# Two transfers of a gated tile on the queue of another engine: a conformer and attention block on one Trainium2 core

## The chip, the cores and the metric

The kernel runs on one core of a Trainium2 chip. A core has TensorE (PE in the rows: matrix products, with weight loads as PEld), VectorE (DVE), ScalarE (ACT), GpSimd (POOL) and SyncE (SP); 16 DMA engines move data between the device's memory and the core's. The metric is the device time of one execution in microseconds. TensorE's clock has two levels, 1.2 and 2.4 GHz; a granted clock of 0.50 in the rows is the lower, 1.00 the upper.

## The reference, cut to what matters

A two-layer transformer block on 512 latent and 256 context tokens of 1024 features. The change lies in the first layer's mixer, a conformer convolution that runs over the context tokens and then over the latent tokens:

```python
def conformer_conv(h, w_pw1, b_pw1, w_dw, b_dw, ln_g, ln_b, w_pw2, b_pw2):
    u = h @ w_pw1 + b_pw1
    a, g = jnp.split(u, 2, axis=-1)
    u = a * jax.nn.sigmoid(g)               # the gate
    u = depthwise_conv(u, w_dw) + b_dw      # 31 taps along the tokens
    u = jax.nn.silu(layer_norm(u, ln_g, ln_b))
    return u @ w_pw2 + b_pw2
```

Around it stand a modulation (shift, scale and gate from a condition vector times a large matrix, `mod_w`), RMS norms, a gated feed-forward with a three-tap convolution, and in the second layer a neighbourhood attention, its output matrix and a second feed-forward. All inputs are float32.

## The kernel before, in words

Features lie on the 128 partitions, tokens along the columns. Every weight block of 128 x 1024 is loaded as float32 into one of four buffers (`w_raw`), ScalarE rounds it to a high part (`hi_of`, L815), GpSimd subtracts that from the raw block to get the low part (`lo_of`, L657), and TensorE sums three products per tile: high x high, high x low, low x high (L1655 to L1657). Each engine runs its own program in order, tied to the others by semaphores only; the order is written out by hand.

The convolution's first matrix takes 16 steps, n = 0 to 7 for the context and n = 8 to 15 for the latent tokens. Step n makes 128 features:

- TensorE (`pw1_step`, L1630) makes the products of the value half into bank 0 and of the gate half into bank 1, then the depthwise matmuls of the step before (`convolve(n - 1)`, L1625). In between and behind stand products with blocks of `mod_w` (`ada_products`, L1599). The depthwise matmuls of step 15 come later, in the second matrix.
- ScalarE (`glu_step`, L881) makes the first high part for step n + 2 when the value half is done, the sigmoid of the gate half (L891) when that is done, then `extra` (tiles of the latent input chain in steps 2 to 6; in step 2 first a square root), the second high part, and the convolution's output of step n - 2 (`convolved`, L878). In the program behind step 10 stand the squares of the context's layer norm (L903), and ahead of step 11 the copy of a row of modulation sums (`ada_rows`, L868), for which TensorE waits before its products with the next chunk of `mod_w` (L1594).
- VectorE (`gated`, L1340) multiplies value and sigmoid into the tile U, and later adds those taps of the convolution that TensorE doesn't (`conv_taps`, L1316: 7 per context step, 15 per latent step).
- SyncE (`spread_u`, L537) waits for the gate, writes U to the device's memory (L544), issues the two weight loads of step n + 3 (`step_loads`, L559, L506), waits until the write has landed, and issues four reads (L554) that bring U back as R: four copies, each shifted by one column, on 32 partitions each, from which a depthwise matmul takes four taps at once. In the last step the reads come ahead of the weight loads. Ahead of `spread_u` and at its end it issues loads of `mod_w` blocks (`ada_load`, L530), 512 KB each, when TensorE has used the block whose buffer they take. `ADA_AT` (L146) spreads them: two in the middle of each even context step, in the latent steps two in the middle of each and two more at the end of each even one.

A weight load waits until GpSimd has made the low part of the block that its buffer held (`w_lo`), which is the block of two steps earlier. The write of U waits for the reads of two steps earlier; the depthwise matmuls of step n wait for its four reads (`r_in`), its diagonal weights (`wd_rdy`) and the output of step n - 2 (`conv`).

All of SyncE's loads go through one queue (q1), ScalarE's through another (q10). ScalarE issues a few loads itself: constants at the start, and 12 `mod_w` blocks in the second matrix (L928).

Of the kernel before, what the change touches and what calls it, by code (L numbers as in the profile page):

```python
# [15 lines left out]
GROUPS, SHIFTS = 8, 4  # L16
PE_GROUPS = {"lat": 4, "ctx": 6}
DVE_TAP0 = SHIFTS * min(PE_GROUPS.values())
BLK32 = P // SHIFTS
# [55 lines left out]
def build(nc, shapes, rows_of, x_t, ctx_t, mod_w, mod_rows, cond_row, cv_w_pw1, cv_w_pw2, na_w_qk, na_w_v, na_w_o, ffn_w_up, ffn_w_down,  # L75
# [3 lines left out]
    KD = D // P  # L79
# [65 lines left out]
    STEPS = 2 * KD  # L145
    ADA_AT = [(0, 2, 0), (0, 0, 0)] * (KD // 2) + [(2, 0, 2), (2, 0, 0)] * (KD // 2)  # L146
    ada_from = []
# [17 lines left out]
    with stack:  # L165
# [3 lines left out]
        def sem(name):  # L169
            return stack.enter_context(nc.semaphore(name))  # L170
# [52 lines left out]
        UW = {s: N[s] + 32 for s in N}  # L223
        RW = {s: N[s] + 28 for s in N}
        V, U, R, Yb, Ghi, Glo = {}, {}, {}, {}, {}, {}
# [24 lines left out]
        with ExitStack() as g:  # L250
# [36 lines left out]
        u_dram = {s: [nc.dram_tensor(f"u_{s}_{i}", (P, UW[s]), F32, kind="Internal").ap() for i in range(2)]  # L287
                  for s in N}
# [5 lines left out]
        u_out = sem("u_out")  # L294
        r_in = {s: [sem(f"r_in_{s}{i}") for i in range(2)] for s in N}
# [3 lines left out]
        conv_pe = sem("conv_pe")  # L299
# [23 lines left out]
        glu = sem("glu")  # L323
# [34 lines left out]
        def vcol(name, i):  # L358

            return vec[:, ds(at[name] + i, 1)]  # L360
# [84 lines left out]
        def side_of(n):  # L445

            return CTX if n < KD else LAT
# [15 lines left out]
        def pw1_of(n):  # L463

            return phases["pw1c" if n < KD else "pw1l"], n % KD // 2, 2 * (n % 2)
# [27 lines left out]
        def _(sp):  # L493
            def load(ph, it, j, first):
                s = ph.slot(j)
                if first and j < ph.ring:
                    if ph.user0[s]:
                        who, n = ph.user0[s]
                        sp.wait_ge(w_lo if who == "lo" else blk, n)
                elif ph.split:  # L500
                    sp.wait_ge(w_lo, it * ph.per + (ph.spl0 + j - ph.ring + 1))
                else:
                    sp.wait_ge(blk, it * ph.per + (ph.blk0 + j - ph.ring + 1))
                kt = ph.kts[j]
                cols = kt * (ph.width if ph.split else P * KD // kt)
                sp.dma_start(raw[s][:, 0:cols], ph.src(it, j)).then_inc(w_in[s], 16)  # L506
# [13 lines left out]
            def ada_load(b):  # L520

                s = b % ADA_RING
                if ADA_RING <= b < CHUNK_BLOCKS:
                    sp.dma_start(first_room(b), mod_w[b * P:(b + 1) * P, :]).then_inc(first_in[b - ADA_RING], 16)
                    return
                if b >= CHUNK_BLOCKS + ADA_RING:
                    sp.wait_ge(ada_blk, b - ADA_RING + 1)
                elif b >= CHUNK_BLOCKS:
                    sp.wait_ge(ada_blk, b - CHUNK_BLOCKS + 1)
                sp.dma_start(ada_raw[s][:, :], mod_w[b * P:(b + 1) * P, :]).then_inc(ada_in[s], 16)  # L530

            def ada_loads(lists):
                for b in range(*lists):
                    if b + ADA_RING < CHUNKS * CHUNK_BLOCKS:
                        ada_load(b + ADA_RING)

            def spread_u(n):  # L537

                side, s, m = side_of(n), n % 2, n % KD
                uw, rw = UW[side], RW[side]  # L540
                sp.wait_ge(glu, n + 1)
                if m >= 2:
                    sp.wait_ge(r_in[side][s], 64 * (m // 2))
                sp.dma_start(u_dram[side][s][:, :], U[side][s][:, :]).then_inc(u_out, 16)  # L544
                if n < STEPS - 1:
                    step_loads(n + 3)
                sp.wait_ge(u_out, 16 * (n + 1))
                if n >= 2:
                    sp.wait_ge(conv_pe, n - 1)
                for i in range(SHIFTS):  # L550
                    d = u_dram[side][s]
                    src = bass.AP(tensor=d.tensor, offset=d.offset + i, ap=[[uw, BLK32], [BLK32 * uw, SHIFTS], [1, rw]])
                    dst = R[side][s][BLK32 * i:BLK32 * (i + 1), :].rearrange("p (j n) -> p j n", n=rw)
                    sp.dma_start(dst, src).then_inc(r_in[side][s], 16)  # L554
                if n == STEPS - 1:
                    step_loads(n + 3)
                ada_loads(ada_from[n][2])

            def step_loads(n):  # L559

                for half in range(2):
                    if n < STEPS:
                        ph = phases["pw1c" if n < KD else "pw1l"]
                        load(ph, n % KD // 2, 2 * (n % 2) + half, n % KD < 2)
                    else:
                        t = 2 * (n - STEPS) + half
                        load(phases["pw2c"], t // 4, t % 4, t < RING)
# [9 lines left out]
            for n in range(STEPS):  # L577
                for half in range(2):
                    ada_loads(ada_from[n][half])
                spread_u(n)  # L580
            step_loads(STEPS + 3)
            seconds = [phases["pw2l"], phases["up0c"]]
            for t in range(2 * KD):
                ph = seconds[t // KD]
# [213 lines left out]
        def _(act):  # L798
# [18 lines left out]
            def hi_ahead(ph, it, j, last):  # L817
                nj, nit, nph = j + ph.ring, it, ph
                if nj >= ph.per:
                    nj -= ph.per  # L820
                    if last:
                        nph, nit = following.get(ph.name), 0
                        if nph is None or not nph.split or nj >= nph.ring:
                            return
                        hi_of(nph, 0, nj, True)
                        return
                    nit = it + 1
                hi_of(nph, nit, nj, False)
# [41 lines left out]
            def convolved(n):  # L870
# [5 lines left out]
                else:  # L876
                    act.wait_ge(conv_pe, n + 1)
                act.activation(V[side][:, m * w:(m + 1) * w], CONV[n % 2][:, 0:w], ACT.Identity,  # L878
                               bias=vcol("cv_b_dw", m)).then_inc(conv, 1)

            def glu_step(n, extra=None):  # L881

                ph, it, j = pw1_of(n)
                w, m = N[side_of(n)], n % KD
                last = it == ph.iters - 1
                act.wait_ge(blk, ph.blk0 + it * ph.per + j + 1)
                hi_ahead(ph, it, j, last)
                act.wait_ge(blk, ph.blk0 + it * ph.per + j + 2)
                if n:
                    act.wait_ge(glu, n)  # L890
                act.activation(glu_s[:, 0:w], bank[1][:, 0:w], ACT.Sigmoid,  # L891
                               bias=vcol("cv_b_pw1", KD + m)).then_inc(sig, 1)
                if extra:
                    extra()
                hi_ahead(ph, it, j + 1, last)
                if n >= 2:
                    convolved(n - 2)

# [172 lines left out]
            ph = phases["v"]  # L1071
# [30 lines left out]
            ph = phases["kq"]  # L1102
# [64 lines left out]
            for it in (ph.iters - 2, ph.iters - 1):  # L1167
                last = it == ph.iters - 1
# [1032 lines left out]
```

## Time and profile before

| | us |
|---|---|
| runs | 1706.21, 1707.32, 1698.0 (median 1706.21) |
| profiled execution | 1699.19 |
| its span, first to last instruction | 1697.4 |
| TensorE busy | 1606.5 (95%) |
| TensorE weight loads busy | 1283.3 (76%) |
| VectorE busy | 737.4 (43%) |
| ScalarE busy | 734.3 (43%) |
| GpSimd busy | 822.1 (48%) |
| steps 0 to 15 | about 45 to 290 us of the span |

Matmuls overlap, so TensorE's busy share is not its share of peak. The chain of work that ended last is TensorE for 79% of the span, VectorE for 7%, issue for 5%, DMA and GpSimd for 3% each. An engine's idle time matters where another engine waits for it.

### The profile page before, as it was taken

Reading aid. Unit: us, or ns where it says so; the run is one execution under the profiler, and the core shown is the slowest. Engines: PE = TensorE matmul, PEld = TensorE weight load, DVE = VectorE, ACT = ScalarE, POOL = GpSimd, SP = SyncE. Lnnn points to the kernel's source line nnn. Section 1 sums busy time; section 2 is a strip of 40 time slices with the busy share of each in tenths; the row PEclk is TensorE's granted clock in tenths of the full one; section 3 lists DMA queues with packets and bytes.
Section 4 is the critical chain, followed back from the end, with each engine's and each line's share of the span. In section 5 each row is a group of like instructions: output and inputs, shape, how many; then the busy total and the mean of one; then the engine's idle time right before and its main releaser. Section 6 shows DMA issues by size and latency. Waiting matters only on the chain.

```text
span 1697.4 us, 25340 instructions
## 1 busy us (share of the span) xinstructions
PE 1606.5 (95%) x9293; PEld 1283.3 (76%) x9293; DVE 737.4 (43%) x1384; ACT 734.3 (43%) x1093; POOL 822.1 (48%) x444
## 2 busy tenths in 40 slices
PE   6789999999999999999999999999996999999996
PEld 2676656769998888888888687777774888888885
DVE  3574796664457444344442714454333433333002
ACT  3431343555765555454322425454453544443221
POOL 1453334558788744444445543242524344444553
PEclk8899999999999999999999999999997999999998
DMA  9677777455565523232774231111112233233321
GB/s 385 205 211 215 208 216 215 137 186 179 180 188 151 152 93 99 87 99 83 284 267 160 83 102 45 48 39 56 45 36 77 65 97 98 88 98 93 100 80 49
DMA packets 71651, 224.82 MB, mean 132 GB/s; under 512 B 8080, under 2 KB 15760, under 8 KB 71312
## 3 DMA queue, kind: packets, MB, share of 16 engines
q1 hardware_dynamic: 68832, 215.72, 40.9%
q10 hardware_dynamic: 2736, 7.95, 1.3%
q8 instruction: 58, 0.95, 0.2%
q14 instruction: 25, 0.20, 0.0%
HBM read 218.13 MB, written 5.51 MB: 132 GB/s over the span
## 4 chain that ended last, share of the span: by engine, by line
PE 79%; DVE 7%; issue 5%; DMA 3%; POOL 3%; ACT 2%; SPq 1%; DVEq 0%; ACTq 0%; POOLq 0%
PE bank L1657 20%; PE bank L1655 20%; PE bank L1656 20%; PE bank L1625 2%; POOL bias L753 2%; PE bank L1975 2%; DVE bank L1316 1%; PE bank L1977 1%; DVE x_lat L1223 1%; PE bank L1976 1%; PE bank L2048 1%; PE bank L2058 1%; PE bank L1599 1%; DMA squares_lat<-in_mod_w 1%; PE bank L1818 1%
## 5 line engine op out<-in xcount | busy, mean ns | idle before, releaser
L657 POOL TENSOR_TENSOR w_lo<-w_raw,w_hi 128x1024 fp32r<-128x1024 f32 (+1 forms) x288 | 686.4, 2389 | 718.1 <-ACT w_hi L815 718.0
L815 ACT ACTIVATE w_hi<-w_raw 128x1024 fp32r<-128x1024 f32 (+1 forms) x288 | 298.8, 1038 | 239.7 <-PE bank L1657 189.7
L1657 PE MATMUL bank<-h_hi_lat,w_lo 128*128 128x512 f32 x856 | 336.9, 394 | 0.0
L1655 PE MATMUL bank<-h_hi_lat,w_hi 128*128 128x512 f32 x856 | 335.8, 392 | 0.6 <-DVE u_lat L1340 0.6
L1656 PE MATMUL bank<-h_lo_lat,w_hi 128*128 128x512 f32 x856 | 335.3, 392 | 0.0
L1655 PEld LDWEIGHTS bank<-h_hi_lat,w_hi 128*128 128x128 f32 x856 | 160.7, 188 | 49.3 <-issue 11.3
L1656 PEld LDWEIGHTS bank<-h_lo_lat,w_hi 128*128 128x128 f32 x856 | 160.7, 188 | 36.4
L1657 PEld LDWEIGHTS bank<-h_hi_lat,w_lo 128*128 128x128 f32 x856 | 160.9, 188 | 33.0
L1655 PE MATMUL bank<-h_hi_ctx,w_hi 128*128 128x256 f32 x544 | 157.2, 289 | 11.1 <-DVE h_lo_ctx L1247 7.3
L1657 PE MATMUL bank<-h_hi_ctx,w_lo 128*128 128x256 f32 x544 | 153.6, 282 | 0.0
L1656 PE MATMUL bank<-h_lo_ctx,w_hi 128*128 128x256 f32 x544 | 153.6, 282 | 0.0
L1657 PE MATMUL bank<-g_hi,w_lo 128*128 128x512 f32 x352 | 138.7, 394 | 0.0
L1656 PE MATMUL bank<-g_lo,w_hi 128*128 128x512 f32 x352 | 138.0, 392 | 0.0
L1655 PE MATMUL bank<-g_hi,w_hi 128*128 128x512 f32 x352 | 136.6, 388 | 0.0
L1452 DVE SCALAR_TENSOR_TENSOR bank<-gate_in,vectors,bank 128x512 f32<-128x512 f32 (+1 forms) x66 | 44.0, 667 | 188.3 <-ACT bank L980 187.9
L1655 PEld LDWEIGHTS bank<-h_hi_ctx,w_hi 128*128 128x128 f32 x544 | 104.0, 191 | 18.7 <-issue 9.8
L1460 DVE TENSOR_TENSOR bank<-gate,bank 128x512 f32<-128x512 f32 (+1 forms) x66 | 40.1, 607 | 155.1 <-ACT gate L988 155.1
L1656 PEld LDWEIGHTS bank<-h_lo_ctx,w_hi 128*128 128x128 f32 x544 | 104.1, 191 | 0.7 <-issue 0.7
L1657 PEld LDWEIGHTS bank<-h_hi_ctx,w_lo 128*128 128x128 f32 x544 | 104.2, 192 | 0.0
L683 POOL TENSOR_TENSOR feature_sum_lat<-feature_sum_lat,sq 128x512 f32<-128x512 f32 x32 | 41.7, 1302 | 117.6 <-ACT sq L950 117.6
L1207 DVE RECIPROCAL root<-root 128x128 f32<-128x128 f32 x6 | 5.7, 953 | 189.7 <-ACT root L839 189.7
L1656 PEld LDWEIGHTS bank<-g_lo,w_hi 128*128 128x128 f32 x352 | 66.1, 188 | 15.5
(224 smaller groups left out, 2708.1 us busy)
## 6 DMA issues: line engine op xcount, KB each, us to landing
w_raw<-in_ffn_w_up SPq DMA_DIRECT2D x132, 512.0 KB, 3.5
w_raw<-in_cv_w_pw SPq DMA_DIRECT2D x48, 512.0 KB, 5.6
w_raw<-in_ffn_w_down SPq DMA_DIRECT2D x48, 448.0 KB, 3.4
ada_raw<-in_mod_w SPq DMA_DIRECT2D x40, 512.0 KB, 6.9
mod_rows<-in_mod_rows SPq DMA_DIRECT2D x32, 512.0 KB, 5.8
w_raw<-in_ffn_w_down SPq DMA_DIRECT2D x24, 512.0 KB, 3.6
shifted_lat<-u_lat SPq DMA_DIRECT2D x32, 270.0 KB, 6.6
w_raw<-in_na_w_qk SPq DMA_DIRECT2D x16, 512.0 KB, 4.0
```

What stands on the lines that cost most here:

```text
L657: pool.tensor_tensor(wlo[s][:, 0:kt * P], raw[s][:, 0:kt * P], whi[s][:, 0:kt * P].bitcast(F32), ALU.subtract).then_inc(w_lo, 1)
L683: pool.tensor_tensor(acc[side][:, :], acc[side][:, :], src, ALU.add).then_inc(done, 1)
L753: ins = pool.tensor_tensor(bias[hp][:, n * 512:n * 512 + 256].rearrange("p (j k) -> p j k", k=NA_KH), rel, mk, ALU.add)
L815: act.activation(whi[s][:, 0:kt * P], raw[s][:, 0:kt * P], ACT.Copy).then_inc(w_hi, 1)
L1223: dve.tensor_tensor(xk, xk, ch.Y[:, ds(t * (2 * n) + j * n, n)], ALU.add).then_inc(x_up, 1)
L1452: dve.scalar_tensor_tensor(tp, g_in[:, 0:n], vcol("ffn_w_dw", m + layer * 3 * KF), tp, ALU.mult, ALU.add).then_inc(tap, 1)
L1460: dve.tensor_tensor(tp, g_out, bank[2 * p + 1][:, 0:n], ALU.mult).then_inc(prod, 1)
L1625: ins = pe.matmul(CONV[n % 2][BLK32 * j:BLK32 * (j + 1), 0:w], diag_w[s][:, c:c + BLK32], R[side][s][:, j * rw + SHIFTS * g:j * rw + SHIFT ...
L1655: pe.matmul(b, whi[s][:, w], hi[:, a], start=(first and k == 0), stop=False)
L1656: pe.matmul(b, whi[s][:, w], lo[:, a], start=False, stop=False)
L1657: ins = pe.matmul(b, wlo[s][:, w], hi[:, a], start=False, stop=(last and k == kts - 1))
L1975: pe.matmul(b, whi[s][:, w], hi[:, a], start=(k == 0), stop=False)
```

## The change

The write of U and its four shifted reads are issued by ScalarE, in two functions called from `glu_step`; SyncE keeps the loads of weights and of modulation blocks. In ScalarE's program the write (with its wait for the gate) stands right behind the sigmoid, the reads (with their wait for the landing) behind the second high part, and `extra` behind the reads. SyncE's program per step is the modulation blocks and the weight loads of step n + 3. The waits for `r_in`, `u_out` and `conv_pe` are the same, on the other engine.

```diff
 @@ SyncE
-            def spread_u(n):
-                sp.wait_ge(glu, n + 1)
-                if m >= 2:
-                    sp.wait_ge(r_in[side][s], 64 * (m // 2))
-                sp.dma_start(u_dram[side][s][:, :], U[side][s][:, :]).then_inc(u_out, 16)
-                if n < STEPS - 1:
-                    step_loads(n + 3)
-                sp.wait_ge(u_out, 16 * (n + 1))
...
-                    sp.dma_start(dst, src).then_inc(r_in[side][s], 16)
-                if n == STEPS - 1:
-                    step_loads(n + 3)
-                ada_loads(ada_from[n][2])
...
             for n in range(STEPS):
                 for half in range(2):
                     ada_loads(ada_from[n][half])
-                spread_u(n)
+                step_loads(n + 3)
+                ada_loads(ada_from[n][2])
 @@ ScalarE
+            def store_u(n):
+                side, s, m = side_of(n), n % 2, n % KD
+                act.wait_ge(glu, n + 1)
+                if m >= 2:
+                    act.wait_ge(r_in[side][s], 64 * (m // 2))
+                act.dma_start(u_dram[side][s][:, :], U[side][s][:, :]).then_inc(u_out, 16)
+
+            def shifted_u(n):
+                side, s = side_of(n), n % 2
+                uw, rw = UW[side], RW[side]
+                act.wait_ge(u_out, 16 * (n + 1))
+                if n >= 2:
+                    act.wait_ge(conv_pe, n - 1)
+                for i in range(SHIFTS):
...
+                    act.dma_start(dst, src).then_inc(r_in[side][s], 16)
...
             def glu_step(n, extra=None):
...
                 act.activation(glu_s[:, 0:w], bank[1][:, 0:w], ACT.Sigmoid,
                                bias=vcol("cv_b_pw1", KD + m)).then_inc(sig, 1)
+                store_u(n)
+                hi_ahead(ph, it, j + 1, last)
+                shifted_u(n)
                 if extra:
                     extra()
-                hi_ahead(ph, it, j + 1, last)
                 if n >= 2:
                     convolved(n - 2)
```

## Rows read from the trace of the kernel before

**Rows 1.** Busy by stretch: TensorE, weight loads, VectorE, ScalarE, GpSimd, clock, DMA share, GB/s.
```profile
45.00:150.00 105.00, 88.94 (x822) 68.55 (x819) 62.56 (x87) 39.18 (x54) 50.24 (x26) 0.92 0.67 192
150.00:290.00 140.00, 134.76 (x803) 83.98 (x802) 102.27 (x153) 45.79 (x64) 53.04 (x31) 1.00 0.80 230
```

**Rows 2.** TensorE's timeline: start, us, line, operation, tiles, count, [idle before <- releaser].
```profile
84.18 4.84 PE L1625 MATMUL bank<-shifted_ctx,diag_w 128*32 128x256 f32 x48 [4.60 <-DMA shifted_ctx<-u_ctx]
...
106.99 2.80 PE L1625 MATMUL bank<-shifted_ctx,diag_w 128*32 128x256 f32 x48 [2.89 <-issue]
...
129.04 4.48 PE L1625 MATMUL bank<-shifted_ctx,diag_w 128*32 128x256 f32 x48 [3.97 <-issue]
...
281.33 7.07 PE L1625 MATMUL bank<-shifted_lat,diag_w 128*32 128x512 f32 x64 [2.83 <-issue]
```

**Rows 3.** Busy by stretch, behind the first of these stalls (columns as in rows 1).
```profile
84.00:86.00 2.00, 1.82 (x20) 1.05 (x24) 2.00 (x2) 0.00 (x0) 0.96 (x1) 0.50 0.83 215
```

**Rows 4.** SyncE's timeline (DMA issues) around step 4.
```profile
95.89 0.83 SPq L530 DMA_DIRECT2D ada_raw<-in_mod_w  x2
96.82 0.38 SPq L544 DMA_DIRECT2D u_ctx<-u_ctx  x1
97.24 0.94 SPq L506 DMA_DIRECT2D w_raw<-in_cv_w_pw  x2
101.44 1.75 SPq L554 DMA_DIRECT2D shifted_ctx<-u_ctx  x4
```

**Rows 5.** DMA issues of the context tile: its writes' median landing; landing of all its transfers.
```profile
u_ctx<-u_ctx SPq DMA_DIRECT2D x8, 144.0 KB, 3.3
...
DMA to landing us min/median/max: 1.8/4.4/7.4
```

**Rows 6.** DMA queue, 98 to 100 us: packets, MB, share of 16 engines.
```profile
q1 hardware_dynamic: 189, 0.71, 99.5%
```

**Rows 7.** DMA queue, 103.5 to 104.5 us (columns as in rows 6).
```profile
q1 hardware_dynamic: 214, 0.22, 108.1%
```

**Rows 8.** ScalarE's timeline in step 10.
```profile
178.41 0.69 ACT L891 ACTIVATE glu_s<-bank,vectors 128x512 f32<-128x512 f32 x1 [6.00 <-PE bank L1657]
...
179.94 0.68 ACT L878 ACTIVATE v_lat<-bank,vectors 128x512 f32<-128x512 f32 x1
180.51 2.64 ACT L903 ACTIVATE squares_ctx<-v_ctx  x8
183.06 0.58 ACT L868 ACTIVATE ada_row<-bank 128x512 f32<-128x512 f32 x1
```

**Rows 9.** VectorE's timeline in step 10: the gate.
```profile
179.13 0.75 DVE L1340 SCALAR_TENSOR_TENSOR u_lat<-bank,vectors,glu_s 128x512 f32<-128x512 f32 x1 [0.76 <-ACT glu_s L891]
```

**Rows 10.** TensorE's timeline in step 10: the modulation product.
```profile
183.78 1.07 PE L1599 MATMUL bank<-ada_raw,cond 128*32 128x512 f32 x8 [1.84 <-ACT ada_row L868]
```

**Rows 11.** GpSimd's timeline: a subtraction that frees a raw weight buffer.
```profile
99.75 2.41 POOL L657 TENSOR_TENSOR w_lo<-w_raw,w_hi 128x1024 fp32r<-128x1024 f32 x1 [4.05 <-ACT w_hi L815]
```

**Rows 12.** ScalarE's timeline: a DMA issue on its own queue.
```profile
299.66 0.34 ACTq L928 DMA_DIRECT2D ada_raw<-in_mod_w  x1
```

**Rows 13.** SyncE's timeline in step 10: the write and the reads.
```profile
179.91 0.33 SPq L544 DMA_DIRECT2D u_lat<-u_lat  x1
...
182.25 1.75 SPq L554 DMA_DIRECT2D shifted_lat<-u_lat  x4
```

**Rows 14.** DMA queues, 302.5 to 303.5 us (columns as in rows 6).
```profile
q1 hardware_dynamic: 87, 0.34, 83.8%
q10 hardware_dynamic: 29, 0.07, 16.7%
```

**Rows 15.** ScalarE's timeline in step 2: the output of step 0.
```profile
79.01 0.45 ACT L878 ACTIVATE v_ctx<-bank,vectors 128x256 f32<-128x256 f32 x1
```

**Rows 16.** SyncE's timeline in step 15: the reads, then weight blocks.
```profile
273.89 1.75 SPq L554 DMA_DIRECT2D shifted_lat<-u_lat  x4
275.69 33.99 SPq L506 DMA_DIRECT2D w_raw<-in_cv_w_pw  x10
```

More of the change, by code:

```diff
@@ L535, in ada_loads @@
                         ada_load(b + ADA_RING)
-            def spread_u(n):
-                side, s, m = side_of(n), n % 2, n % KD
-                uw, rw = UW[side], RW[side]
-                sp.wait_ge(glu, n + 1)
-                if m >= 2:
-                    sp.wait_ge(r_in[side][s], 64 * (m // 2))
-                sp.dma_start(u_dram[side][s][:, :], U[side][s][:, :]).then_inc(u_out, 16)
-                if n < STEPS - 1:
-                    step_loads(n + 3)
-                sp.wait_ge(u_out, 16 * (n + 1))
[L548 to L553, printed above, removed]
-                    sp.dma_start(dst, src).then_inc(r_in[side][s], 16)
-                if n == STEPS - 1:
-                    step_loads(n + 3)
-                ada_loads(ada_from[n][2])
             def step_loads(n):
@@ L879, in convolved @@
                                bias=vcol("cv_b_dw", m)).then_inc(conv, 1)
+            def store_u(n):
[11 more added lines that the diff above has]
+                for i in range(SHIFTS):
+                    d = u_dram[side][s]
+                    src = bass.AP(tensor=d.tensor, offset=d.offset + i, ap=[[uw, BLK32], [BLK32 * uw, SHIFTS], [1, rw]])
+                    dst = R[side][s][BLK32 * i:BLK32 * (i + 1), :].rearrange("p (j n) -> p j n", n=rw)
+                    act.dma_start(dst, src).then_inc(r_in[side][s], 16)
             def glu_step(n, extra=None):
```

## The prediction

> **What bounds the kernel now.** The change touches the sixteen steps of the convolution's first matrix (eight context, eight latent) and nothing after about 290 us, so I split the span into stages first. From 150 to 290 us TensorE works for 134.8 of 140 us, from 45 to 150 us for 88.9 of 105 [rows 1]: the latent steps are bound by matrices, the context steps hold most of the idle time.
>
> Then TensorE's own waits, in order of time [rows 2]. Before the depthwise matmuls (L1625) of context steps 2, 4 and 6 it idles 4.60, 2.89 and 3.97 us, before those of the last latent step 2.83 us. These matmuls wait for the four shifted reads, those of odd steps and of the other latent steps don't. After 4.60 and 3.97 us of idleness the same 48 matmuls take 4.84 and 4.48 us instead of 2.80, at a granted clock of 0.50 (1.2 GHz, the lower of the two levels) [rows 3]; after 2.89 and 2.83 us they run at full speed. So a stall near four microseconds also costs 1.7 to 2.0 us behind it.
>
> Why the reads are late is seen in the DMA issues of step 4 [rows 4]: two modulation blocks at 95.89, the write of the gated tile at 96.82 behind them, two weight blocks at 97.24, the reads only at 101.44, when the write has landed. Of the context tile's transfers the quickest, a write, landed in 1.8 us, the median write in 3.3 [rows 5]; here it took 4.62. The DMA engines are full then (99.5% at 0.71 MB in 2 us [rows 6], so a 512 KB block is 1.48 us), and the reads move 0.22 MB in one us [rows 7], so 142 KB is 0.67 us and the four 2.7 us.
>
> Last, step 10, the latent step after which ScalarE has squares and a modulation row to make [rows 8 to 10]. ScalarE goes straight from sigmoid (178.41) to the convolution's output (179.94), eight squares (180.51, 2.64 us) and the modulation row (183.06, 0.58 us). TensorE's next modulation product waits for that row, 1.84 us, and starts at 183.78.
>
> **The change part by part.**
>
> *SyncE loses two waits per step, five issues.* It no longer stands behind the gate and the landing of the write. Modulation blocks still wait for TensorE, weight blocks for the subtraction on GpSimd that frees their buffer. In an odd context step that subtraction is long done when the gate comes: the one of 99.75 [rows 11] frees a block that SyncE loads only after the gate of step 5. So the two weight blocks of each odd step move up by most of a step, into the burst of the even step before them: six blocks instead of four, 8.9 us instead of 5.9. In latent steps they move from the gate to mid-step, where the engines have gaps; nothing there waits for DMA, so I cost it at nothing (its cover is that no latent step but the last waited for its reads; without it each would pay up to one block, 1.48 us).
>
> *ScalarE gains five issues and three waits per step.* One issue on its queue took 0.34 us [rows 12]; four reads take 1.75 us [rows 4]. After the sigmoid it now waits for VectorE's gate (0.75 us in step 10 [rows 9]), issues the write, makes the next high part, waits for the write's landing, issues the reads, and only then does the rest. Behind these waits stand the second high part of a step (about 1.1 us later; needed one and a half steps on, so hidden), the latent tiles of the input chain, the convolution's output (needed one step on, hidden), and what follows a step.
>
> *Step 10: on the path.* Sigmoid to 179.10, gate to 179.88, write issued at about 179.95; it lands, as before, 2.34 us after its issue (179.91 to 182.25 [rows 13]; the weight blocks that followed it are gone by then, so not slower), 182.25; reads issued to 184.0; output 0.68 us less overlap, 184.6; squares 2.6, row 0.6: done at 187.8, where it was 183.64. TensorE starts 4.1 us later. Below: 3.0 if the squares, which partly waited for VectorE in the trace, run shorter by a microsecond; above: 5.1 if the write takes the context median of 3.3. I take 4.1, the row of this very step. TensorE is then idle for some 6 us, longer than both stalls that dropped the clock, so 2.0 us more (0 to 2.5): step 10 costs **6.1**.
>
> *Even context steps: reads against a larger burst.* On its own queue the write needn't follow the two modulation blocks, so it lands at about 99.2 instead of 101.44. The reads then share the engines with what is left of six blocks. How the engines share is shown where ScalarE already loads: its two blocks are issued from 299.66 on [rows 12], SyncE's one comes later, and in the microsecond from 302.5 the later one gets 87 packets, ScalarE's queue 29 [rows 14]. So one transfer of each queue goes in turn, whole shares of an engine at a time. The Trainium skill says so too (DMA: Bandwidth & Descriptors, section Queues, rings and completion order: an engine round-robins between queues by packets of several descriptors).
>
> By turns, a read of 0.67 us passes only when a weight block of 1.48 us has. From 100 us some four blocks are left, and the four reads end with the third or fourth: landing about 108.5 in step 4 instead of 107.0, **+1.5** (bounds: -2.9, the stall gone, to +3.0, both extra blocks ahead). In step 2 the reads would land near 83.7, but the depthwise matmuls also wait for the output of step 0 (79.01 before [rows 15]), which now stands behind the square root of the input chain, itself behind the reads' issue and so some 5 us later: output near 84. That meets 84.18: 0 (-0.5 to +2). Step 6 repeats step 2's landing, 13.4 us after its products: 0 (-4.0 to +1.5).
>
> *The last step.* SyncE held its weight blocks until the reads were issued: 273.89, then 275.69 [rows 16]. Now one of them (the buffer comes free near 275.6) takes a turn among the reads: **+1.3** (0 to 1.5; with the clock dropped, +3).
>
> In a section of the same page, Issuing engines are not separate DMA queues, the Trainium skill says that starting DMAs on several engines saves only issue time, since all share the same engines. It speaks against the change; the trace's 4.62 us write against the best of 1.8 shows a wait in line that a second queue can shorten. By the rule the even steps move by nothing, and the sum would be 7.4 instead of 8.9.
>
> **Sum.** 6.1 + 1.5 + 1.3 = 8.9 us, rising to 12.5 if steps 4 and 15 also drop the clock. The profiled execution took 1699.19 us (span 1697.4 and 1.8 around it): 1708. The three timed runs have 1698.0, 1706.21, 1707.32, so the profiled one is 7 us under their median; from the median the same sum gives **1715**, and that I predict.
>
> **The rivals.**
>
> *Faster: the second queue frees the reads.* If the engines give the short reads more than turns, or the blocks of the odd steps come later than I think, the stalls of steps 2, 4 and 6 go: 11.5 us and 3.7 us of clock, 15.2. Less step 10's 6.1, that is -9: 1697. For it: the write is plainly stuck in line [rows 4]. Against it: the bytes are the same, the burst larger, and the turn-taking [rows 14]. It decides where the reads land within 9 us of the step's products; the total turns negative when the three stalls shrink by over 7.4 us together.
>
> *No change: step 10 is absorbed.* VectorE's chain bounds steps 12 to 14 in part; if it has slack the delay is caught up there, and 0 to 4 us remain: 1708. Against it: VectorE's own tile of step 11 waits for the sigmoid behind that same delay. In this case too the reads leave when they did, as they wait for the same landing.
>
> *Slower: ScalarE becomes the bound.* High parts late by the landing wait make GpSimd's subtraction and then the products late, the clock drops at every even step: 12.5 + 2 + 1.5 + another 2 to 4, about 19: 1725. For it: ScalarE has table loads and input-chain work in steps 2 to 6. Against: it idles most of a step.
>
> **How the numbers follow.** Chances: forecast 0.50 (its own range +4 to +13: 1710 to 1719), freed reads 0.13, absorbed 0.17, bound by ScalarE 0.20. Half a per cent is 8.5 us, about what a measurement can tell here. Faster: most of the freed reads, 0.09. Slower: half the forecast and the last rival, 0.46. Same: 0.45. Range: from the freed reads at a median start, 1698, to the last rival, 1725.
>
> **What would show it.** Right: TensorE's modulation product after the depthwise matmuls of step 9 starts near 188 (shifted by what came before), with a clock of 0.50 behind it; on ScalarE the write, then the reads, stand between sigmoid and squares; step 4's depthwise matmuls idle for over 3 us. Wrong: no idle time over 1 us before the even steps' matmuls (the freed reads), a row at 184 (no wait on ScalarE), or products that wait for GpSimd's low parts (ScalarE the bound).

## The result, and the profile after

The changed kernel takes 1726.8 us (median of 4 runs, 1724.71 to 1729.75), the kernel before 1705.05 in the same comparison: ratio 1.0144, 95% interval 1.0123 to 1.0165. The forecast was 1715 with a range up to 1725, so the sign was right and the size was not: 21.8 us instead of 9. The profiled execution took 1729.75 us, its span is 1728.0 us, 30.6 longer than the span of before; the profiled pair lies further apart than the medians, because before's profiled run is among its fastest and the changed kernel's is its slowest.

Busy time by stretch of the changed kernel, columns as in [rows 1]:

```profile
45.00:150.00 105.00, 74.07 (x676) 57.65 (x676) 63.86 (x77) 35.80 (x49) 43.05 (x22) 0.84 0.55 172
150.00:290.00 140.00, 132.53 (x757) 83.43 (x750) 94.82 (x146) 41.34 (x55) 46.35 (x24) 0.97 0.70 206
```

From 45 to 150 us, in the context steps, TensorE is busy for 74 of 105 us instead of 89, at a mean clock of 0.84 instead of 0.92; from 150 to 290 us, which no longer hold the last latent step, it is busy some 2 us less. So most of the loss sits where I had forecast almost nothing. TensorE's timeline of the changed kernel says in which steps (start, duration, [idle before <- releaser]); the depthwise matmuls are now L1627, the modulation products L1601:

```profile
60.31 4.49 PE L1627 MATMUL bank<-shifted_ctx,diag_w 128*32 128x256 f32 x48 [3.22 <-DMA shifted_ctx<-u_ctx]
...
93.77 5.04 PE L1627 MATMUL bank<-shifted_ctx,diag_w 128*32 128x256 f32 x48 [10.36 <-ACT v_ctx L857]
...
119.90 5.35 PE L1627 MATMUL bank<-shifted_ctx,diag_w 128*32 128x256 f32 x48 [5.80 <-DMA shifted_ctx<-u_ctx]
...
148.39 5.03 PE L1627 MATMUL bank<-shifted_ctx,diag_w 128*32 128x256 f32 x48 [7.65 <-DMA shifted_ctx<-u_ctx]
...
208.80 1.93 PE L1601 MATMUL bank<-ada_raw,cond 128*32 128x512 f32 x8 [5.68 <-ACT ada_row L847]
...
310.58 8.45 PE L1627 MATMUL bank<-shifted_lat,diag_w 128*32 128x512 f32 x64 [4.31 <-issue]
```

Against [rows 2 and 10] the idle time before these groups grew by 5.76 us in step 2, 2.91 in step 4, 3.68 in step 6, 3.84 in step 10 and 1.48 in step 15. Step 0 had this row before:

```profile
58.07 2.80 PE L1625 MATMUL bank<-shifted_ctx,diag_w 128*32 128x256 f32 x48 [0.77 <-DMA shifted_ctx<-u_ctx]
```

so it adds 2.45. With 1.8 us at two latent steps that is 21.9 us of idle time. The same six groups also take longer, by 1.69, 0.20, 2.55, 0.55, 0.86 and 1.38 us in order of time, 7.2 together: the granted clock over them is 0.50 to 0.61 in the first five and 0.83 in the last, where before it was 1.00 in all but those of steps 2 and 6. That makes 29 of the 30.6 us, and all 30.6 lie ahead of the next stage. Its first context product, in TensorE's timeline of before and of the changed kernel:

```profile
375.93 0.38 PE L1655 MATMUL bank<-h_hi_ctx,w_hi 128*128 128x256 f32 x1 [1.95 <-DVE h_lo_ctx L1247]
```

```profile
406.53 0.39 PE L1657 MATMUL bank<-h_hi_ctx,w_hi 128*128 128x256 f32 x1 [2.71 <-DVE h_lo_ctx L1249]
```

Why are the reads of step 4 late? SyncE's and then ScalarE's timeline of the changed kernel around step 4, which answer to [rows 4]:

```profile
105.69 0.80 SPq L530 DMA_DIRECT2D ada_raw<-in_mod_w  x2
106.53 4.38 SPq L506 DMA_DIRECT2D w_raw<-in_cv_w_pw  x4
...
110.59 0.33 SPq L506 DMA_DIRECT2D w_raw<-in_cv_w_pw  x1
```

```profile
106.58 0.34 ACTq L866 DMA_DIRECT2D u_ctx<-u_ctx  x1
107.02 1.06 ACT L794 ACTIVATE w_hi<-w_raw 128x1024 fp32r<-128x1024 f32 x1 [1.85 <-DVE u_ctx L1342]
112.43 1.76 ACTq L879 DMA_DIRECT2D shifted_ctx<-u_ctx  x4
```

The last SyncE line shows the fourth of the four weight blocks by itself. The two modulation blocks are out ahead of the write, as before (105.69 and 106.06). But SyncE no longer waits for the gate, so the weight blocks are not behind the write: three are issued at 106.53, 107.01 and 107.49, around it, and the fourth at 110.59, still ahead of the reads. The write lands 5.85 us after its issue, where it took 4.62. What each queue moved meanwhile (q10 is ScalarE's; stretches of one us: 107.5 to 108.5, 108.5 to 109.5, 109.5 to 110.5, 113.5 to 114.5, 115.5 to 116.5; packets, MB, share of 16 engines):

```profile
q1 hardware_dynamic: 64, 0.25, 88.2%
...
q1 hardware_dynamic: 110, 0.40, 99.0%
...
q1 hardware_dynamic: 86, 0.29, 72.3%
q10 hardware_dynamic: 76, 0.09, 23.7%
...
q1 hardware_dynamic: 114, 0.41, 101.1%
...
q10 hardware_dynamic: 160, 0.17, 96.9%
q1 hardware_dynamic: 18, 0.04, 15.7%
```

For nearly three microseconds after its issue not a packet of the write moves (from 106.5 to 107.5 q1 is alone as well), then it shares with weight blocks issued within half a microsecond of it. The reads, issued from 112.43 on, move nothing before 114.5, until the blocks issued earlier are nearly through. Step 2 is alike: write issued at 76.49, none of its packets before 79.5. With free engines a write moves within a microsecond of its issue (step 10: issued at 201.08, first packets between 201.5 and 202, landed at 203.24). So in these steps the two queues behave like one line in order of issue, and transfers issued together share.

That was in the trace of before, too. [Rows 14], on which I built the turn-taking, show two queues that share; I took SyncE's block for the later one. SyncE's timeline of before says when it was issued:

```profile
299.85 0.33 SPq L506 DMA_DIRECT2D w_raw<-in_cv_w_pw  x1
```

That lies 0.19 us behind ScalarE's first block [rows 12] and 0.19 ahead of its second, at 300.04: transfers issued together, which tells nothing of turns.

Step 2 loses most, and by another wait. ScalarE's timeline of the changed kernel in step 2:

```profile
76.49 0.34 ACTq L866 DMA_DIRECT2D u_ctx<-u_ctx  x1
76.94 1.06 ACT L794 ACTIVATE w_hi<-w_raw 128x1024 fp32r<-128x1024 f32 x1 [2.45 <-DVE u_ctx L1342]
83.78 1.93 ACTq L879 DMA_DIRECT2D shifted_ctx<-u_ctx  x4
85.80 1.28 ACT L818 ACT_TABLE_LOAD   x1 [7.80 <-issue]
87.09 0.58 ACT L818 ACTIVATE bank<-bank 128x512 f32<-128x512 f32 x1
91.89 1.38 ACT L833 ACTIVATE h_hi_lat<-squares_lat,modulation 128x512 fp32r<-128x512 f32 x2 [4.22 <-DVE squares_lat L1239]
93.18 0.45 ACT L857 ACTIVATE v_ctx<-bank,vectors 128x256 f32<-128x256 f32 x1
```

The write takes 7.3 us to land, ScalarE stands still for it, and the square root, VectorE's part and the output of step 0 come behind: output at 93.18, where it was 79.01 [rows 15]. TensorE waits 10.36 us for that output, not for the reads.

Step 10 went as the prediction has it: write at 201.08, reads at 203.24 (2.16 us), output, squares, row at 208.07, TensorE 5.68 us idle.

### The profile page after: what moved, and what is told of

Its sections match the earlier page's. It is cut to its first block, busy times and chain, and to the rows that moved or that the text cites. A ratio compares the mean times of both kernels' runs of the same rounds, so it can differ in the third digit from the quotient of the medians.

```text
span 1728.0 us, 25340 instructions
## 1 busy us (share of the span) xinstructions
PE 1615.2 (93%) x9293; PEld 1286.8 (74%) x9293; DVE 742.4 (43%) x1384; ACT 734.5 (43%) x1093; POOL 821.9 (48%) x444
## 4 chain that ended last, share of the span: by engine, by line
PE 78%; DVE 6%; issue 5%; DMA 4%; POOL 3%; ACT 2%; ACTq 1%; SPq 1%; DVEq 0%; POOLq 0%
PE bank L1657 20%; PE bank L1658 20%; PE bank L1659 20%; PE bank L1627 3%; POOL bias L732 2%; PE bank L1977 1%; DMA u_ctx<-u_ctx 1%; PE bank L1979 1%; PE bank L1978 1%; DVE x_lat L1225 1%; PE bank L2050 1%; PE bank L1601 1%; PE bank L2060 1%; DMA squares_lat<-in_mod_w 1%; DMA shifted_ctx<-u_ctx 1%
## 5 line engine op out<-in xcount | busy, mean ns | idle before, releaser
L1657 PEld LDWEIGHTS bank<-g_hi,w_hi 128*128 128x128 f32 x352 | 66.1, 188 | 15.1
```

The costliest lines, as they stand in the source:

```text
L1657: pe.matmul(b, whi[s][:, w], hi[:, a], start=(first and k == 0), stop=False)
```

## The experiments

**Theory A**: the order in which transfers are issued decides; ScalarE's in-order wait for the landing does the rest. **Rival B**: the two queues take turns, or a second queue costs by itself.

| kernel | median us | before beside it | ratio, 95% interval |
|---|---|---|---|
| changed kernel | 1726.8 | 1705.05 | 1.0144, 1.0123 to 1.0165 |
| e1_hold_weights | 1728.86 | 1703.76 | 1.0141, 1.0094 to 1.0187 |
| e2_scalar_order | 1720.17 | 1703.76 | 1.0086, 1.0051 to 1.0121 |
| e3_both | 1716.24 | 1703.76 | 1.0068, 1.0036 to 1.0101 |
| e4_blocks_behind | 1693.87 | 1703.76 | 0.9945, 0.9924 to 0.9966 |
| e6_write_first | 1719.91 | 1701.75 | 1.0108, 1.0077 to 1.0140 |
| e7_write_first_order | 1715.60 | 1701.75 | 1.0075, 1.0048 to 1.0103 |
| e8_scalar_blocks_behind | 1719.37 | 1701.75 | 1.0095, 1.0067 to 1.0124 |
| e9_one_queue_reads_first | 1697.74 | 1701.75 | 0.9971, 0.9956 to 0.9985 |
| e10_same_order | 1725.06 | 1701.64 | 1.0125, 1.0106 to 1.0144 |
| e11_same_order_scalar_mended | 1717.85 | 1701.64 | 1.0075, 1.0049 to 1.0100 |
| e12_e4_order_on_scalar | 1712.08 | 1701.64 | 1.0074, 1.0053 to 1.0094 |
| e13_write_alone_on_scalar | 1710.69 | 1701.64 | 1.0064, 1.0042 to 1.0085 |
| e14_layout_control | 1713.39 | 1702.03 | 1.0065, 1.0044 to 1.0086 |
| e17_e4_order_on_scalar_2 | 1698.39 | 1702.03 | 0.9974, 0.9952 to 0.9995 |
| e18_write_alone_2 | 1704.79 | 1702.03 | 1.0019, 0.9999 to 1.0039 |
| e19_write_alone_e4_order | 1697.33 | 1702.03 | 0.9970, 0.9947 to 0.9993 |
| e15_same_order_2 | 1713.29 | 1703.30 | 1.0051, 1.0025 to 1.0078 |
| e16_same_order_mended_2 | 1706.57 | 1703.30 | 1.0007, 0.9981 to 1.0033 |

### First round: hold the blocks, mend ScalarE's order, move blocks in the kernel before

**e1_hold_weights** holds the weight blocks until the gate, in the changed kernel:

```diff
                 for half in range(2):
                     ada_loads(ada_from[n][half])
+                sp.wait_ge(glu, n + 1)
                 step_loads(n + 3)
```

> The changed kernel, but SyncE waits for the gate of step n before it issues the weight blocks of step n + 3, as it did before the change. Theory A (issue order): the DMA engines serve the transfers of both queues in the order in which they were issued, and the write and the reads are late because two to four more blocks are issued ahead of them. Then the idle time before the depthwise matmuls of steps 0, 4 and 6 (3.2, 5.8 and 7.6 us after the change) falls back to about 1, 3 and 4, that of step 2 (10.4) only to about 7, as ScalarE's order still holds its square root up, and that of the modulation product of step 10 stays at 5.7: about 1714 us (1709 to 1718). Rival B (turns): each queue gets its turn whatever stands in the other; the held blocks then change each landing by one turn, 1.5 us at most: about 1723.

1728.86 us: a miss for both. Its step 10, SyncE's and then ScalarE's timeline, shows what I had overlooked:

```profile
189.56 1.09 SPq L506 DMA_DIRECT2D w_raw<-in_cv_w_pw  x2
```

```profile
189.56 0.37 ACTq L867 DMA_DIRECT2D u_lat<-u_lat  x1
190.03 1.06 ACT L795 ACTIVATE w_hi<-w_raw 128x1024 fp32r<-128x1024 f32 x1 [1.28 <-DVE u_lat L1343]
194.23 2.66 ACTq L880 DMA_DIRECT2D shifted_lat<-u_lat  x4
```

The gate releases both engines at once, and the write shares with two weight blocks in every step: 4.67 us instead of 2.16. The context steps get better (step 2 waits 6.41 us instead of 10.36, step 6 3.69 instead of 7.65), step 10 gets worse (9.09 instead of 5.68). The kernel before never had this: SyncE issued the write first and the blocks 0.4 us behind it [rows 4].

**e2_scalar_order** (the changed kernel; in step 2 the root and the first output stand ahead of the reads, in step 10 the reads stand behind the squares and the modulation row) and **e3_both** (e2 with e1's wait):

```diff
+                if first:
+                    first()
                 store_u(n)
                 hi_ahead(ph, it, j + 1, last)
-                shifted_u(n)
+                if first:
+                    convolved(n - 2)
+                if not reads_later:
+                    shifted_u(n)
...
                 if n == KD + 2:
                     ln_c_squares()
+                    ada_rows(1)
+                    shifted_u(n)
```

> The changed kernel, but on ScalarE the square root and the output of step 0 stand ahead of the reads' wait in step 2, and in step 10 the reads stand behind the squares and the modulation row. SyncE as changed. Theory: ScalarE's program order costs the time of steps 2 and 10 by itself. Step 10's idle time falls from 5.7 to about 1.8 us, with some 2 us of clock behind it; step 2's from 10.4 to about 5, where the reads themselves end it: 11 us less, about 1716 us (1712 to 1720). Rival: the late transfers set both steps anyway, and only step 10's 4 us come back: about 1722.

> Both edits together on the changed kernel: weight blocks held for the gate, and ScalarE's order of steps 2 and 10. If the two causes (issue order of the transfers, program order on ScalarE) are the whole of it, the time is that of the kernel before within its noise: about 1704 us (1699 to 1709). If the second queue itself costs time (issue on ScalarE, its waits for the landing), 1712 or more stays.

1720.17 and 1716.24 us. ScalarE's order at the two places is worth some 10 to 12 us here (e2 against the changed kernel, e3 against e1), but 12 us stay open. By what was expected that spoke for B.

**e4_blocks_behind** is the kernel before, with the two modulation blocks of each even context step behind the reads instead of ahead of the write (they are one group of the list, so one line moves; where the expectations of e9 and e12 have one of the two stay ahead of the write, that is not so):

```diff
-                for half in range(2):
-                    ada_loads(ada_from[n][half])
+                ada_loads(ada_from[n][0])
                 spread_u(n)
...
+                ada_loads(ada_from[n][1])
                 ada_loads(ada_from[n][2])
```

> The kernel before, everything on SyncE, but the two modulation blocks of each even context step are issued behind the shifted reads instead of ahead of the write. Theory A (issue order): the write of steps 2, 4 and 6 lands in about 2 us, the reads some 4 to 5 us earlier, the idle time of 4.6, 2.9 and 4.0 us before their matmuls falls under 1 us each and the clock stays up: about 1690 us (1686 to 1697). Rival (bandwidth): the bytes are the same and the reads still share the engines with two weight blocks; each stall shrinks by one block, 1.5 us: about 1699.

1693.87 us, faster than both kernels. TensorE's timeline of e4 before the depthwise matmuls of steps 2, 3 and 6:

```profile
80.05 2.80 PE L1625 MATMUL bank<-shifted_ctx,diag_w 128*32 128x256 f32 x48 [1.14 <-DMA shifted_ctx<-u_ctx]
...
91.64 2.80 PE L1625 MATMUL bank<-shifted_ctx,diag_w 128*32 128x256 f32 x48 [1.95 <-issue]
...
121.34 4.27 PE L1625 MATMUL bank<-shifted_ctx,diag_w 128*32 128x256 f32 x48 [2.59 <-issue]
```

The waits of steps 2, 4 and 6, 4.60, 2.89 and 3.97 us in [rows 2], become 1.14, none and 2.59; steps 3 and 5 get waits of 1.95 and 0.45. That is 6.1 us instead of 11.5, with the same bytes on the same queue, and the context write's median landing is 1.8 us instead of 3.3 [rows 5]. What the change sought was to be had without a second queue, by the order of issue.

### Second round: hold the blocks for the landing

**e6_write_first** (the changed kernel), **e7_write_first_order** (with e2's order): SyncE waits until the write has landed. **e8_scalar_blocks_behind** (e2's order): until the reads have landed. **e9_one_queue_reads_first**: e4 with the weight blocks behind the reads.

```diff
+                if n < STEPS - 1:
+                    sp.wait_ge(u_out, 16 * (n + 1))
+                else:
+                    sp.wait_ge(r_in[side_of(n)][n % 2], 64 * (n % KD // 2 + 1))
                 step_loads(n + 3)
```

> ScalarE issues write and reads as in the change, in the change's order; SyncE now waits until the write of step n has landed before it issues the weight blocks of step n+3, and in the last step until the reads have landed, so write, reads and blocks meet the transfer engines nearly as before the change. Theory (the loss is the order in which transfers are issued, plus ScalarE's step 10): the write lands in about 3.5 us again, step 2's root is in time, the context stalls return to those of before, only step 10's modulation row stays late: 1709 us (1705 to 1713). Rival (a transfer on ScalarE's queue, or ScalarE's wait for the write, costs by itself wherever it stands): 1717 or more.

> The kernel above with ScalarE's order mended as in e2 (step 2's root and first convolved tile ahead of the reads, step 10's squares and modulation rows ahead of the reads). Theory: nothing is left of the loss, 1704 us (1700 to 1708), as before the change. Rival (the second queue costs by itself): 1712 or more, as e3 gave.

> ScalarE issues write and reads, in e2's order; SyncE waits in every step until the reads have landed before it issues the weight blocks and the later modulation blocks. Theory (issue order decides, whichever queue): near e4, which put blocks behind the reads on one queue, 1694 us (1689 to 1701), unless the blocks themselves become late. Rival (the second queue costs by itself): 1706 or more.

> e4 (all on SyncE's queue, one modulation block ahead of the write, one behind the reads) with the two weight blocks of each step behind the reads as well. Theory: reads start some 2 us sooner, the stalls left at steps 4, 6 and 15 (1.9, 2.6, 2.8 us in e4) shrink: 1688 us (1683 to 1694). Rival (the stalls left are the write's landing and the reads' own time, or the weights get late): 1693 or more.

1719.91, 1715.60, 1719.37 and 1697.74 us: theory A missed all four. Each hold moves the collision. The page of DMA issues between 28 and 320 us (KB each, median us to landing) has for e7:

```profile
shifted_ctx<-u_ctx ACTq DMA_DIRECT2D x32, 142.0 KB, 6.4
u_lat<-u_lat ACTq DMA_DIRECT2D x8, 272.0 KB, 2.1
u_ctx<-u_ctx ACTq DMA_DIRECT2D x8, 144.0 KB, 2.5
```

The write is quick (2.5 us, 3.3 before [rows 5]), but its landing now releases blocks and reads together, and the context reads take 6.4 us instead of 4.5. In e8 the reads are quick too (3.0 us), but the weights come late: ScalarE's high part stands waiting for its block, and the sigmoid, and with it the gate, come behind it. Products wait in place of the depthwise matmuls. ScalarE's timeline of e8, then TensorE's waits of e8 by releaser (us, times, longest):

```profile
100.75 1.06 ACT L795 ACTIVATE w_hi<-w_raw 128x1024 fp32r<-128x1024 f32 x1 [4.90 <-DMA w_raw<-in_cv_w_pw]
```

```profile
PE bank L1664 <- DVE u_ctx L1349: 10.1, 5, 4.1
...
PE bank L1664 <- POOL w_lo L637: 4.2, 1, 4.2
```

In e9, too, the wait moves: products of the context steps wait 2.1, 1.0 and 2.2 us in its timeline, and the gain is 0.29%, less than e4's. So none of the three kernels with two queues had the order of before. On one queue, order of issue is free; on two, it takes a signal.

### Third round: the order of before, by signal

ScalarE signals each issue with an activation of one column (0.20 us), and SyncE issues its blocks on it: **e10_same_order** (ScalarE's order as in the change), **e11_same_order_scalar_mended** (e2's order), **e12_e4_order_on_scalar** (e4's order of transfers, ScalarE's order mended), **e13_write_alone_on_scalar** (the kernel before with only the write on ScalarE; the second high part goes ahead of `extra`, as in the change).

```diff
+        marks = sb("marks", 2 * 16)
...
                 act.dma_start(u_dram[side][s][:, :], U[side][s][:, :]).then_inc(u_out, 16)
+                act.activation(marks[:, 2 * n:2 * n + 1], ident[:, 0:1], ACT.Copy).then_inc(u_issued, 1)
...
+                sp.wait_ge(u_issued, 2 * n + (2 if n == STEPS - 1 else 1))
                 step_loads(n + 3)
+                sp.wait_ge(u_issued, 2 * n + 2)
                 ada_loads(ada_from[n][2])
```

> ScalarE issues write and reads at the change's places in its stream; behind the write's issue and behind the reads' issue it adds one activation of one column that signals SyncE, and SyncE issues the weight blocks on the first signal (in the last step on the second) and the third group of modulation blocks on the second. So all transfers are issued in the order of the kernel before, on two queues. Theory (issue order of transfers, plus ScalarE's own order): the write lands in 3.3 us and the context reads in some 4.5 us as before, only ScalarE's waits for the write stay; about as e6 or better, 1712 us (1707 to 1718). Rival (a second queue costs by itself): no better than e6, 1718 to 1725.

> The kernel above with ScalarE's order mended as in e2. Theory: transfers in the order of before and ScalarE's late products mended, so nothing of the loss is left but two small activations a step: 1705 us (1700 to 1709). Rival (the second queue, or ScalarE's waits wherever they stand, cost by themselves): 1712 or more, as e3 and e7 gave.

> The order of e4 (one modulation block ahead of the write, weight blocks behind its issue, the other modulation blocks behind the reads' issue) with write and reads on ScalarE's queue, ScalarE's order mended. Theory (the order decides, whichever queue): as e4, 1695 us (1690 to 1700). Rival (the second queue costs by itself): 1704 or more.

> The kernel before with the write alone on ScalarE's queue; SyncE issues weight blocks on ScalarE's signal, waits for the write and issues the reads, so ScalarE never waits for a write it has just issued (only, before the next write, for the one before). Theory (no cost in the queue): 1704 us (1700 to 1708), as before the change. Rival (the queue costs by itself): 1710 or more.

1725.06, 1717.85, 1712.08, 1710.69 us: all as B has it. But e13 reaches the first context product of the next stage at 376.54 us, before at 375.93, and still ends 11 us later, after the last transfer that I had moved. The waits there are the same; the products are longer. TensorE's groups by form from 380 us on (busy us, mean ns of one), before and e13:

```profile
L1657 PE MATMUL bank<-h_hi_lat,w_lo 128*128 128x512 f32 x688 | 271.0, 394 | 0.0
L1656 PE MATMUL bank<-h_lo_lat,w_hi 128*128 128x512 f32 x688 | 269.6, 392 | 0.0
L1655 PE MATMUL bank<-h_hi_lat,w_hi 128*128 128x512 f32 x688 | 267.5, 389 | 0.0
```

```profile
L1666 PE MATMUL bank<-h_hi_lat,w_hi 128*128 128x512 f32 x688 | 272.0, 395 | 0.0
L1668 PE MATMUL bank<-h_hi_lat,w_lo 128*128 128x512 f32 x688 | 271.6, 395 | 0.0
L1667 PE MATMUL bank<-h_lo_lat,w_hi 128*128 128x512 f32 x688 | 271.6, 395 | 0.0
```

My signal tensor stood among the first tensors and moved all behind it by 128 bytes. The third round mixed two causes.

### Fourth round: the layout taken out

**e14_layout_control** is the kernel before with that tensor, unused; e15 to e18 are e10 to e13 with the tensor behind all others; **e19_write_alone_e4_order** is e18 in e4's order.

```diff
+        sb("marks", 2 * 16)
```

> The kernel before with an unused tensor of 32 columns among the small ones, which shifts every tensor behind it by 128 bytes, as in e10 to e13. If the shift is what makes their products longer: 11 us slower than before, 1713 us (1710 to 1716), all of it after 28 us and most of it after 380 us, with 395 ns for the 128x512 product of h_hi_lat and w_hi instead of 389. Rival (it was the signals or the second queue): as before, 1702.

1713.39 us, as expected, +11 from one unused tensor; the three products take 396, 395 and 395 ns. In its profile 6.7 of the 14.2 us lie behind the convolution's stage, not most of them as I wrote; the rest lies within it: longer waits for the reads (4.44 us in step 4 instead of 2.89, 4.70 in step 6 instead of 3.97) and the lower clock behind them.

> e12 (the transfer order of e4, write and reads on ScalarE's queue) with the signal tensor behind all others. If layout and ScalarE's waits are all: 1700 us (1696 to 1704), some 6 us over e4, as e12 was over it at 376 us. If the second queue costs by itself over the whole stage: 1706 or more.

> e13 (the order of before, the write alone on ScalarE's queue, so ScalarE doesn't wait for it to land) with the signal tensor behind all others. If a queue costs nothing by itself: as before, 1702 us (1699 to 1705). Otherwise 1708 or more.

> The order of e4 with the write alone on ScalarE's queue and the reads on SyncE's. If the order of issue decides and a queue costs nothing: as e4, 1695 us (1691 to 1699), and the difference to the run with the reads on ScalarE as well is what ScalarE's wait for the write's landing costs, some 6 us. If the write's queue costs: 1700 or more.

> e10 (all transfers in the order of before, write and reads on ScalarE's queue at the change's places) with the signal tensor behind all others. What is left over before is what ScalarE's in-order waits cost: e10 was 14 us behind before at 376 us, so 1716 us (1711 to 1720). If the order of transfers were all of the loss: 1704.

> e11 (the kernel above with step 2's root and step 10's squares and modulation rows ahead of the reads) with the signal tensor behind all others: e11 was 9 us behind before at 376 us, so 1711 us (1706 to 1715). If the two places mended were all that ScalarE's waits cost: 1704.

1698.39, 1704.79, 1697.33, 1713.29, 1706.57 us. With the write alone on ScalarE (e18) the time is that of before, 1.0019; with e4's order and write and reads on ScalarE (e17) it is below that of before. So B is gone at the size that was forecast for it, 6 us or more. A cost of a few microseconds is not excluded: e18's interval reaches 1.0039, and e17 and e19 lie some 4 to 5 us above e4, which has the same order on one queue (0.9974 and 0.9970 against 0.9945, intervals that overlap); ScalarE's waits are in that difference too. The 6 us that I expected between e17 and e19 for ScalarE's wait are not there (1 us). e15 and e16 split the loss. The median landing of the context write, 5.3 us in the changed kernel, falls to 2.8 and 2.2; that of the context reads is 4.8 and 5.4 us, where it was 4.5 before and 3.6 in the changed kernel, so what the order gives back is the write's landing. What is left in e15 is ScalarE's order, seen in TensorE's timeline of e15 and then of e16, steps 2 and 10:

```profile
88.29 5.35 PE L1633 MATMUL bank<-shifted_ctx,diag_w 128*32 128x256 f32 x48 [8.52 <-ACT v_ctx L861]
...
193.56 1.93 PE L1607 MATMUL bank<-ada_raw,cond 128*32 128x512 f32 x8 [6.63 <-ACT ada_row L851]
```

```profile
82.99 4.48 PE L1639 MATMUL bank<-shifted_ctx,diag_w 128*32 128x256 f32 x48 [4.00 <-issue]
...
187.26 1.93 PE L1613 MATMUL bank<-ada_raw,cond 128*32 128x512 f32 x8 [3.97 <-ACT ada_row L851]
```

By the ratios: from the changed kernel to e15 (the order of transfers restored) 0.0093, some 16 us; from e15 to e16 (ScalarE's order at steps 2 and 10 mended) 0.0044, some 7 us; from e16 to before 0.0007, nothing that can be told from zero. The intervals leave each share some 6 us of play, and the two comparisons ran on different chips. ScalarE's waits are not all mended in e16: in step 10 the write still waits for the gate ahead of squares and row, so TensorE idles 3.97 us for the row, before 1.84. Its profiled execution (1712.15 us, above its median of 1706.57) reaches the next stage at 384.56 us, 8.6 later than before's. How much of that is in the median stays open.

## Why the prediction was wrong, step by step

*Step 10: right.* Forecast 4.1 us of idle time and 2.0 of clock; the profile shows 3.84 and 0.86. The step is most of the forecast's 8.9 us; of the 29 us found it is 4.7.

*SyncE loses two waits: seen, and costed wrongly.* The bursts of six blocks came as worked out (two modulation blocks from 105.69, four weight blocks from 106.53 to 110.59). I gave that no price of its own, because I had the write go past the blocks. SyncE's wait for the gate was not overhead: it was what put the write ahead of the weight blocks. In the latent steps, too, the earlier blocks were costed at nothing; two waits of 1.14 and 0.65 us appeared there.

*Even context steps: the failing step.* "On its own queue the write needn't follow the two modulation blocks, so it lands at about 99.2" was wrong: the write followed everything issued before it, and shared with what was issued beside it. "So one transfer of each queue goes in turn" was read from [rows 14] without the issue time of the block that it speaks of. Forecast for steps 2, 4 and 6: 1.5 us; measured: 12.4 us of idle time and 3.3 of clock, and 4.1 us more in step 0, which I had not priced at all.

The Trainium skill states the turns (DMA: Bandwidth & Descriptors, section Queues, rings and completion order). The traces show them only between transfers issued within about half a microsecond of each other: in step 4 the write has no packet for nearly three microseconds while blocks issued 0.9 and 0.5 us ahead of it move. The Trainium skill's section Issuing engines are not separate DMA queues, on the same page, says that a second issuing engine saves only issue time. e16 and e18 agree: with the order of before kept there is no gain, and no loss that can be told from zero (1.0007, 0.9981 to 1.0033; 1.0019, 0.9999 to 1.0039). The prediction weighed this rule and sided against it.

*Step 2: right wait, wrong size.* That the output of step 0 would stand behind the square root and the reads was forecast, bounded at +2 us, with a landing near 2.4 us; at 7.3 us it costs 5.76. The two causes compound: a late landing on a queue is one thing, an in-order engine that stands waiting for it makes everything behind it late.

*Last step: right size.* +1.3 forecast, +3 with the clock dropped; measured 1.48 idle and 1.38 of clock. The block did not take a turn among the reads: issued at 301.28, 0.63 us ahead of them, it moved first, and all but one of the reads' packets came from 304 on.

*The rivals.* The time came out near where "ScalarE becomes the bound" had it (1725). That is chance: the clock did drop at the even steps, but not behind late products, for TensorE's wait for GpSimd's low parts is 3.9 us, before 3.8. Freed reads did exist as a possibility, as e4 shows, only not through a second queue.

## What to carry to other kernels

Before moving a transfer to another queue, list what will have been issued when it is issued: in this kernel that list set its landing, whichever queue it was on, and a wait that looks like idle time on the old queue may be what keeps that list short. If a short transfer stands in line, first issue the long ones behind it on the same queue: one moved line (e4) gave 0.55%, with an interval of 0.34 to 0.76%, the best of all kernels run. And put a wait for a landing on an engine that has nothing else to do, or behind all work that others wait for.

## What the runs showed of the hardware that was not expected

- Two hardware queues behaved as one line in order of issue while the engines were full (in step 4 the write had no packet for nearly 3 us, with free engines its first came within 1 us); transfers issued at the same moment shared (the write of e1's step 10: 4.67 us with two 512 KB blocks beside it, 2.16 without). What keeps that order is not shown by any run here.
- An unused tensor of 32 columns (128 bytes a partition) that shifts the tensors behind it made the kernel before 0.65% slower (0.44 to 0.86%): 128x512 products at 396, 395 and 395 ns instead of 389, 392 and 394. Which operand's place matters was not tried. An experiment that adds a tensor should put it behind all others, or run a control.
